# A float32 kernel: first weight unit in halves, attention stage reordered, TensorE passes on constants between the first heads

## The edit

The first unit is split in two halves, each with its own semaphore, and the first unit's products go over the first half of the contraction for both outputs before the second half. The constants are loaded in two parts (identity and eps first), the load of units 1 to 3 waits for `x`, and a square root table is loaded before `x` arrives. In attention, the transposes of the latents stand before the `mv` product; unit splits and copies are reordered; q's transposes no longer wait for k; all but two of the q and k transposes' copies go to VectorE; the heads start after four of the eight copies; TensorE makes passes on constants before and between the first three heads' steps and at the start; and the output product takes its units in the order (0,0), (1,0), (0,1), (1,1) of (column half, contraction half), with half of the transposes ahead of it.

```diff
+QK_BANKS = (5, 6, 7, 2, 0, 1, 3, 4)
+QK_OF_ACT = (4, 5)
...
-C_ID, C_TRI, C_STRI = 0, 128, 256
-C_MASK = 384
+C_ID, C_EPS, C_FIRST = 0, 128, 132
+C_TRI, C_STRI, C_MASK = C_FIRST, C_FIRST + 128, C_FIRST + 256
 C_MASKT = C_MASK + TRI
...
 C_IOTA = C_INV + HALF
-C_EPS = C_IOTA + TOPK
-C_END = C_EPS + 1
+C_END = C_IOTA + TOPK
...
-BUSY_BEFORE = {N_FFN1: 0, N_MIX: 3, N_FFN2: 3, N_SSD: 10}
+BUSY_BEFORE = {N_FFN1: 3, N_MIX: 3, N_FFN2: 3, N_SSD: 10}
 WHOLE_NO = {n: i for i, n in enumerate(BUSY_BEFORE)}
...
     for u in range(RING):
+        if u == 1:
+            sp.wait_ge(x_loaded[NT - 1], 16)
         load_unit(u, u)
...
     def load_units(first, end, stored=0):
...
-    loaded = RING
+    load_units(RING, A_FFN2 - 3)
+    load_units(A_FFN2 - 3, A_FFN2 - 2, 1)
+    load_units(A_FFN2 - 2, A_FFN2 - 1, -1)
+    loaded = A_FFN2 - 1
     for layer, first in enumerate((A_PLE0 + 1, A_PLE1 + 1)):
...
             act.wait_ge(lw_used, i * 12 + (SPLIT_UNITS[no - HIGHS] + 1))
+        if u == A_FFN1 and i == 0:
+            half = UNIT // 2
+            copy(w_hi[:, 0, 0:half], lw[:, 0, 0:half]).then_inc(first_hi, 1)
+            copy(w_hi[:, 0, half:], lw[:, 0, half:]).then_inc(hi_ready, 1)
+            return
         copy(w_hi[:, no % HIGHS, :], lw[:, u % RING, :]).then_inc(hi_ready, 1)
...
     def split(last):
...
     def norm(n, ahead=0):
         if n == N_FFN1:
+            act.wait_ge(warm_set, 1)
+            nc.scalar.activation(warm[:, 0:1], warm[:, 1:2], ACT.Sqrt)
             act.wait_ge(consts_loaded, 16)
...
-        for i in range(0, 4, 2):
+        def mqk_copy(i):
             multiplied(A_MIX + 3 + i + 1)
             copy(mqkT[:, 2 * i:2 * i + 2, :], bank[4 + i][:, :].rearrange("p (k s) -> p k s", s=S)).then_inc(mqk_act, 1)
-        split(A_MIX + 9)
+        mqk_copy(0)
         act.wait_ge(latent_act, 1)
...
                                      accum_out=lss[:, c, t:t + 1]).then_inc(lat_squared, 1)
+        split(A_MIX + 7)
         act.wait_ge(lat_mean, 1)
         nc.scalar.activation(lrt[:, :, :], lms[:, :, :], ACT.Sqrt).then_inc(lat_root, 1)
+        mqk_copy(2)
+        split(A_MIX + 9)
+        for i, n in enumerate((2, 2, 1)):
+            act.wait_ge(cT_done, i + 1)
+            copy(cT[0][:, 2 * i:2 * i + n, :], bank[2 + i][:, 0:n * S].rearrange("p (k s) -> p k s", s=S)).then_inc(cT_act, 1)
         multiplied(A_MIX + 9)
...
             copy(mv[:, t, :], bank[t][:, :]).then_inc(mv_act, 1)
-        for i, n in enumerate((2, 2, 1)):
-            act.wait_ge(cT_done, i + 1)
-            copy(cT[0][:, 2 * i:2 * i + n, :], bank[2 + i][:, 0:n * S].rearrange("p (k s) -> p k s", s=S)).then_inc(cT_act, 1)
         multiplied(A_MIX + 11)
...
                 copy(vv[:, t, 4 * c:4 * c + 4, :], src[:, :, NOPE:]).then_inc(kv_act, 1)
-        for i in range(0, 8, 2):
+        nc.scalar.activation(warm[:, N_MIX:N_MIX + 1], ident[:, 0:1], ACT.Exp)
+        for i in QK_OF_ACT:
             act.wait_ge(qkT_done, i + 1)
             dst = (qT, kT)[i // 4]
-            copy(dst[0:QK, 2 * (i % 4):2 * (i % 4) + 2, :], bank[i][0:QK, :].rearrange("p (h s) -> p h s", s=S)).then_inc(qkT_act, 1)
+            copy(dst[0:QK, 2 * (i % 4):2 * (i % 4) + 2, :], bank[QK_BANKS[i]][0:QK, :].rearrange("p (h s) -> p h s", s=S)).then_inc(qkT_act, 1)
...
         def exps_of(g):
...
             act.wait_ge(catT_done, b + 1)
-            copy(xT[0][:, 2 * b:2 * b + 2, :], bank[b][:, :].rearrange("p (k s) -> p k s", s=S)).then_inc(catT_act, 1)
+            copy(xT[0][:, 2 * b:2 * b + 2, :], bank[4 + b][:, :].rearrange("p (k s) -> p k s", s=S)).then_inc(catT_act, 1)
         split(A_FFN2 + AHEAD)
...
     def group_root(m, g):
...
-    act.dma_start(consts[:, :], consts_d).then_inc(consts_loaded, 16)
+    act.dma_start(consts[:, 0:C_FIRST], consts_d[:, 0:C_FIRST]).then_inc(consts_loaded, 16)
     act.dma_start(gain_col[:, :, :], gain_cols_d).then_inc(gain_col_loaded, 16)
     norm(N_FFN1, A_FFN1 + 1)
+    act.dma_start(consts[:, C_FIRST:], consts_d[:, C_FIRST:]).then_inc(others_loaded, 16)
     act.dma_start(pos_i[:, 0:S], pos_row.partition_broadcast(P)).then_inc(pos_loaded, 16)
...
+    def first_low(half):
+        dve.wait_ge((first_hi, hi_ready)[half], 1)
+        part = slice(half * (UNIT // 2), (half + 1) * (UNIT // 2))
+        V.tensor_tensor(w_lo[:, 0, part], lw[:, 0, part], w_hi[:, 0, part].bitcast(F32),
+                        ALU.subtract).then_inc((first_lo, lo_ready)[half], 1)
     def low_part(u, i=0):
...
         no = SPLIT_NO[u]
+        if u == A_FFN1 and i == 0:
+            first_low(1)
+            return
         dve.wait_ge(hi_ready, i * 12 + (no + 1))
...
                                        ALU.mult, ALU.mult).then_inc(normed, 1)
-        split(ahead)
+        if n != N_FFN1:
+            split(ahead)
         if n in T_OF:
             if n == N_FFN1:
+                first_low(0)
                 dve.wait_ge(gain_col_loaded, 16)
             for b in range(4):
+                if n == N_FFN1 and b == 2:
+                    split(ahead)
                 dve.wait_ge(xT_act, 4 * WHOLE_NO[n] + b + 1)
...
     def positions():
...
         V.tensor_copy(u1[:, 1, LATENT // 2:], bank[3][:, 0:LATENT // 2]).then_inc(latent_dve, 1)
-        for i in range(1, 4, 2):
+        def mqk_copy(i):
             multiplied(A_MIX + 3 + i + 1)
...
+        split(A_MIX + 6)
         dve.wait_ge(lat_squared, 4)
...
         V.tensor_scalar(lms[:, 1, :], lss[:, 1, :], 1.0 / KV_RANK, EPS, ALU.mult, ALU.add).then_inc(lat_mean, 1)
+        mqk_copy(1)
         dve.wait_ge(lat_root, 1)
...
                                    vecs[:, V_KVN:V_KVN + KV_RANK], ALU.mult, ALU.mult).then_inc(lat_normed, 1)
-        split(A_MIX + 11)
+        mqk_copy(3)
...
             low_of(cT, slice(2 * i, 2 * i + n), bank[2 + i][:, 0:n * S]).then_inc(cT_dve, 1)
+        split(A_MIX + 11)
...
         split(A_MIX + 14)
-        for i in range(1, 8, 2):
-            dve.wait_ge(qkT_done, i + 1)
-            dst = (qT, kT)[i // 4]
-            V.tensor_copy(dst[0:QK, 2 * (i % 4):2 * (i % 4) + 2, :], bank[i][0:QK, :].rearrange("p (h s) -> p h s", s=S)).then_inc(qkT_dve, 1)
+        for i in range(8):
+            if i not in QK_OF_ACT:
+                dve.wait_ge(qkT_done, i + 1)
+                dst = (qT, kT)[i // 4]
+                V.tensor_copy(dst[0:QK, 2 * (i % 4):2 * (i % 4) + 2, :],
+                              bank[QK_BANKS[i]][0:QK, :].rearrange("p (h s) -> p h s", s=S)).then_inc(qkT_dve, 1)
...
         def normalise(m):
...
             bias = mask
-            if g == 0:
-                dve.wait_ge(qkT_act, 4)
-                dve.wait_ge(qkT_dve, 4)
             if g >= HEADS:
...
                 normalise(0)
+        def cat_low(b):
+            dve.wait_ge(catT_act, b + 1)
+            low_of(xT, slice(2 * b, 2 * b + 2), bank[4 + b][:, :]).then_inc(catT_dve, 1)
+        for b in range(2):
+            cat_low(b)
         normalise(1)
-        for b in range(4):
-            dve.wait_ge(catT_act, b + 1)
-            low_of(xT, slice(2 * b, 2 * b + 2), bank[b][:, :]).then_inc(catT_dve, 1)
         split(A_MIX + 15)
-        multiplied(A_FFN2 - 2)
-        add_to_h([(4 + t, t, 0) for t in range(NT)], last=False)
-        add_last(E_MIX, A_FFN2, [(6 + t, t, BANK) for t in range(NT)])
+        for b in range(2, 4):
+            cat_low(b)
+        multiplied(A_FFN2 - 1)
+        add_to_h([(t, t, 0) for t in range(NT)], last=False)
+        add_last(E_MIX, A_FFN2, [(2 + t, t, BANK) for t in range(NT)])
...
     def group_mean(m, g):
...
+    V.memset(warm[:, :], 1.0).then_inc(warm_set, 1)
     norm(N_FFN1, A_FFN1 + 1)
...
         no = SPLIT_NO[u]
-        pe.wait_ge(lo_ready, i * 12 + (no + 1))
+        if u == A_FFN1 and i == 0:
+            pe.wait_ge(first_lo, 1)
+        else:
+            pe.wait_ge(lo_ready, i * 12 + (no + 1))
         return w_hi[:, no % HIGHS, :], w_lo[:, u % RING, :]
...
     def product(o, lhsT, rhs, start, stop, **more):
...
     def norm(n):
...
-        stay_busy(0, BUSY_BEFORE[n])
+        if n == N_FFN1:
+            for _ in range(2 * BUSY_BEFORE[n]):
+                mm(bank[0][:, 0:P], ident, ident, True, True)
+        else:
+            stay_busy(TURN_BANK if n == N_FFN2 else 0, BUSY_BEFORE[n])
         for t in range(NT):
...
                 w = [a.rearrange("p (k n) -> p k n", k=KD) for a in next_unit(u + g, i)]
-                for ft in range(2):
-                    for k in range(KD):
+                whole, halved = [range(KD)], [range(KD // 2), range(KD // 2, KD)]
+                for part, ft in ((part, ft) for part in (halved if (u, g) == (A_FFN1, 0) and j == 0 else whole) for ft in range(2)):
+                    for k in part:
                         if ft == 0:
                             arrived(k)
+                        if (u, j, g, ft, k) == (A_FFN1, 0, 0, 0, KD // 2):
+                            pe.wait_ge(lo_ready, 1)
```

(63 more changed lines are left out.)

## The program it belongs to

```python
x = x + FFN_RES * swiglu(rms_norm(x, ffn1_norm), ffn1_w_gate, ffn1_w_up, ffn1_w_down)
u = rms_norm(x, mix_norm) @ w_in
c_q, c_kv, k_rope, mq, mk, mv = jnp.split(u, cuts, axis=-1)
# 8 heads: q = rms_norm(c_q) @ w_uq, k and v from rms_norm(c_kv) @ w_ukv, rotary part, causal softmax
a_out = mla_attention(c_q, c_kv, k_rope, positions, mla_q_norm, mla_w_uq, mla_kv_norm, mla_w_ukv)
# 8 heads of 64: causal softmax of mq.mk / 8 - slope * |distance|, times mv
b_out = moba_attention(mq, mk, mv, positions)
x = x + jnp.concatenate([a_out, b_out], axis=-1) @ w_out
x = x + FFN_RES * swiglu(rms_norm(x, ffn2_norm), ffn2_w_gate, ffn2_w_up, ffn2_w_down)
return rms_norm(x, final_norm)   # then the second block, with its own final norm
```

## Baseline

| | before |
|---|---|
| time, median of 3 runs | 2419.77 us (2417.15 the lowest) |
| profiled execution, its time and its span | 2419.37 us, 2417.6 us |
| TensorE matmul busy | 2100.5 us, 87% of the span |
| VectorE busy | 1730.7 us, 72% |
| ScalarE busy | 786.6 us, 33% |
| TensorE matmul busy in 0 to 20 us | 6.79 us, granted clock 0.94 |
| in 260 to 280 us (v, q and kv products, first transposes) | 15.32 us |
| in 280 to 300 us (transposes, first heads) | 18.13 us, granted clock 0.91 |
| in 300 to 320 us (heads, output transposes) | 18.64 us |

### One profiled run, no edit

How to read it: one execution, slowest core, us unless ns; L and a number is a source line. 1 busy time by engine, 2 the same in 40 slices (tenths; PEclk the granted TensorE clock), 3 DMA queues, 4 the chain that set the end, 5 groups by cost and what they waited for, 6 DMA issues and landing times.

```text
span 2417.6 us, 26693 instructions
## 1 busy us (share of the span) xinstructions
PE 2100.5 (87%) x9134; PEld 1369.8 (57%) x9134; DVE 1730.7 (72%) x3722; ACT 786.6 (33%) x1463; POOL 584.6 (24%) x520
## 2 busy tenths in 40 slices
PE   7999899999999888887877778999887988887777
PEld 7998789989877444432322227977553442322224
DVE  5555665558766888878887866646878787878786
ACT  4334653346574221212111116334312221211114
POOL 0000000000101344444444330000334444444430
PEclk9999999999999999999999999999999999999999
DMA  6554325544325999999999994533899999999994
GB/s 249 189 182 171 135 95 185 189 176 165 126 99 195 421 419 420 414 417 407 408 419 414 406 400 176 192 139 139 343 419 420 410 409 419 410 418 419 404 420 187
DMA packets 101210, 726.82 MB, mean 301 GB/s; under 512 B 11616, under 2 KB 11744, under 8 KB 13280
## 3 DMA queue, kind: packets, MB, share of 16 engines
q0 software_dynamic: 74016, 539.00, 54.3%
q1 hardware_dynamic: 25200, 181.41, 20.7%
q10 hardware_dynamic: 1872, 4.88, 0.6%
HBM read 724.21 MB, written 1.05 MB: 300 GB/s over the span
## 4 chain that ended last, share of the span: by engine, by line
PE 23%; DMA 22%; DVE 14%; issue 12%; ACT 2%; POOL 1%; DVEq 0%; POOLq 0%; ACTq 0%; SPq 0%
PE bank L1901 22%; DMA arena<-in_uv,expert 22%; DVE arena L1783 3%; DVE arena L1832 2%; POOL arena L641 1%; DVE top_i L1734 1%; DVE arena L1756 1%; DVE arena L1726 1%; DVE top_i L1724 1%; DVE arena L1760 1%; DVE sel_i L1762 1%; DVE top_v L1729 0%; DVE top_v L1721 0%; DVE lw_rounded L1183 0%; DVE sel_s L1737 0%
## 5 line engine op out<-in xcount | busy, mean ns | idle before, releaser
L1901 PE MATMUL bank<-arena 128*128 128x512 f32 (+4 forms) x2416 | 1062.9, 572 | 257.0 <-DVE arena L1783 250.6
L1901 PEld LDWEIGHTS bank<-arena 128*128 128x128 f32 (+2 forms) x2416 | 413.1, 192 | 817.7 <-DVE arena L1783 522.8
L641 POOL DMA_INDIRECT arena<-in_uv,expert x512 | 573.8, 1121 | 1168.4 <-PE bank L1901 641.7
L1832 DVE SCALAR_TENSOR_TENSOR arena<-arena,xn 128x1024 f32<-128x1024 f32 x512 | 626.9, 1225 | 238.7 <-DMA arena<-in_uv,expert 219.9
L1183 DVE TENSOR_TENSOR lw_rounded<-lw,w_hi 128x2048 fp32r<-128x2048 f32 x169 | 389.4, 2306 | 220.7 <-ACT w_hi L692 217.6
L1090 ACT ACTIVATE act_h<-hid 128x1 f32<-128x1 f32 x512 | 103.6, 203 | 1040.1 <-DVE arena L1832 1039.7
L1901 PE MATMUL bank<-xT_hi,w_hi 128*128 128x256 f32 x1320 | 413.6, 313 | 4.4 <-DVE xT_lo L1224 4.4
L692 ACT ACTIVATE w_hi<-lw 128x2048 fp32r<-128x2048 f32 x169 | 323.3, 1915 | 257.1 <-PE bank L1901 230.9
L1901 PE MATMUL bank<-xT_hi,lw_rounded 128*128 128x256 f32 x1320 | 373.7, 283 | 0.0
L1901 PE MATMUL bank<-xT_lo,w_hi 128*128 128x256 f32 x1320 | 373.6, 283 | 0.0
L1901 PEld LDWEIGHTS bank<-xT_hi,w_hi 128*128 128x128 f32 x1320 | 252.6, 191 | 29.0 <-issue 25.9
(11 more groups left out here) (249 smaller groups left out, 1489.8 us busy)
## 6 DMA issues: line engine op xcount, KB each, us to landing
lw<-in_units SPq DMA_DIRECT2D x169, 1024.0 KB, 4.8
arena<-in_uv,expert POOLq DMA_INDIRECT x512, 12.5
wide<-in_wide POOLq DMA_DIRECT2D x2, 1024.0 KB, 11.4
gain<-in_gains ACTq DMA_DIRECT2D x4, 512.0 KB, 7.3
wide<-in_units SPq DMA_DIRECT2D x2, 1024.0 KB, 7.5
h<-in_x SPq DMA_DIRECT2D x2, 512.0 KB, 5.9
arena<-in_ret_consts ACTq DMA_DIRECT2D x1, 1024.0 KB, 4.8
out<-xn SPq DMA_DIRECT2D x2, 512.0 KB, 2.6
```

The lines of the kernel that those rows point to most:

```text
L641: nc.gpsimd.indirect_dma_start(out=rows_uv[:, slot, :], out_offset=None, in_=table, in_offset=bass.IndirectOffsetOnAxis(ap=expert[par][:, ...
L1832: V.scalar_tensor_tensor(rows_uv[:, slot, 0:D], rows_uv[:, slot, 0:D], 1.0, xn[:, tile, :], ALU.mult, ALU.mult, accum_out=hid[par][:, k:k ...
L1901: return nc.tensor.matmul(o, lhsT, rhs, start=start, stop=stop, **more)
```

## Forecast, written ahead of the run

TensorE, by what it waits for, was taken to set the end in the first 20 us and attention; 4.5 + 2.2 + 1.3 + 1.2 = 9.2 us off 2419.8, predicted 2410.5 us, range 2403 to 2417.

## Timing with the edit

About level: a run takes 0.28% less time than it did.

| | before | changed |
|---|---|---|
| median of 9 runs | 2420.16 us | 2412.97 us (2411.08 to 2415.69) |
| ratio to before | | 0.9972 (95% interval 0.9963 to 0.998) |
| span of the profiled execution | 2417.6 us | 2411.8 us |

The kernel became 7.2 us faster by the medians. One of the nine runs of before took 6504 us; it is left out of the ratio.

The account below looks back on a forecast made before the run.

Parts of the forecast that it names:

- The latents' idle time: Attention, ahead of the q product: with the latents' transposes ahead of the value product, TensorE's idle 2.23 us before 265.20 go.
- q's transposes that no longer wait for k: Attention: some 2.4 us idle before 279.80 ends, but VectorE's work and nine passes leave the first probabilities about 1.3 us earlier.
- The start: First 20 us: two table loads gone 2.56 us, low part halved about 1.15, smaller transfers perhaps 0.8; together 4.5 us.
- the two feed-forward stages around them keep it busy without a gap: Feed-forward stages around attention: TensorE has no gap there, so what is gained ahead of them carries to the end.
- The second unit: Start: the 4.5 us hold if this unit is ready; the risk was lateness because its load waits for x.
- The output product: End of attention: the idle 0.57 us goes and some of the transposes fill earlier gaps, 1.2 us.
- The way to the slower side: Start and attention: passes (about 4 us) on TensorE's path, late second unit, starving splits; about 2423 us, no separate chance.

## Looking back

### Why the prediction was right, and where a size was off

The prediction said that TensorE sets the end in the first 20 us and in the attention stage, that removed idle time carries to the end, and that the sum is 4.5 + 2.2 + 1.3 + 1.2 = 9.2 us. (Taken from 2419.8 this is 2410.6; the forecast said 2410.5.) Measured were 7.2 us by the medians (2420.16 to 2412.97) and 6.5 us at the mixer's norm; the mechanism held in the main, two terms were too large, and a third met its number with help that the forecast did not foresee.

**The main cause of the outcome** is idle time of TensorE taken out of two places, the start and attention. In attention, putting the latents' transposes back behind the value product lengthened the stage by 2.5 us, and letting q's transposes wait for k again added 1.1 us, after 1.5 us for a fall of the clock were taken off. By the medians the two edits cost more, 4.9 and a further 1.5 us. With the start undone and attention changed alone the kernel took 2415.88 us against 2420.13 before and 2412.97 with both. So attention is worth 4.2 us and the start 2.9 by the medians.

**The latents' idle time**, the 2.2 us that TensorE waited ahead of the q product, was forecast as 2.2 us: right, 2.5 by the run that puts it back.

**q's transposes that no longer wait for k, less the passes on constants and VectorE's splits and copies, forecast 1.3 us: right in sum, in part by luck.** With the 2.2 of the latents it is 3.5 forecast. In the two traces the q and k transposes come 4.73 us earlier counted from attention's norm, and from there to the first turn of probabilities it takes 1.34 us more (11.01 against 9.67), which leaves 3.4. The passes hold the first turn back as it said (4.0 us of TensorE's time); VectorE's six copies were done at 278.74 us, and VectorE then waited 0.90 us for the first scores behind the passes. What the prediction left out is the clock, on both sides. The trace of before had a granted clock of 0.50 within its q and k transposes, which took 5.33 us against 3.67 us for the same 32 at full clock in the kernel with both waits put back; this up to 1.7 us is part of the 3.4, and how often it happens is open. And it counted the passes as a cost only. In the one trace without them the first turn came 2.2 us sooner, at 281.14, but then the granted clock was 0.57 for 4 us, and the stage ended only 0.2 us earlier.

**The start** (the root's table loaded early, the first unit's low part halved, smaller early transfers) was forecast as 4.5 us: the term that was mis-sized; it measured 2.7 at attention's norm, and 2.9 by the medians. Two things took the rest in this trace, and a third in others. First, the chain ahead of the first product shrank by 3.8 us, not 4.5: the first square starts at 4.49 us instead of 7.45, but then ScalarE waits 1.61 us for the first unit's transfer. Second, the first product at 12.81 us fell into a low stretch of the clock, 26 products 0.21 us apart against 16 before (0.12 us apart at the full clock). Executions of the same start differ in this, so it belongs to the execution: the old start showed 16 and 27 such products, the new start 26, 16, 13, and in two traces none. With about the same number of them, the new start is ahead at attention's norm by 3.8 us (210.15 against 206.38) and 3.6 us (209.11 against 205.55). Third, when the start ran at full clock the gain was capped: the step that failed there is that "the two feed-forward stages around them keep it busy without a gap". In the three traces with a full-clock start TensorE waited 1.71, 2.58 and 2.76 us near 44 us for the sixth unit, whose high part stood behind the position angles on ScalarE. As an estimate, the old start at full clock would reach attention's norm at 209.11 - 16 x 0.09 = 207.7 us; the new start did at 206.06 us without the six early products on the identity and at 206.47 us without the passes at the first heads, both at full clock up to there, so the cap left 1.2 to 1.6 us. With the angles moved two rounds later, that high part ran 7.2 us earlier and TensorE had no wait; the kernel took 2411.72 us, not clear of the scatter of 2412.97, and this trace was at the lower clock for 13 products. The second unit, named as a risk, was not late: the trace has no idle time of TensorE between 12.81 us and the end of the stage.

On the variation of the start the Trainium skill, "TensorE: Matmul & The Clock Gate", Part 1 (What's actually happening), says that the number of slow products at a kernel's start is "run-variable". The traces agree: 26, 16, 13 and 0 with the same instructions.

**The output product**, whose transposes were to fill earlier gaps, was forecast as 1.2 us: mis-sized; it measured 0.2 (from the last turn of probabilities to the next norm 27.84 us against 28.06). The step counted transposes that move into gaps as gained. Only half of them moved; they still take TensorE's time, 1.03 us for the eight at 318.40, and the idle 0.57 us ahead of the old second batch became a new idle 0.45 us ahead of the first product.

**The way to the slower side** did not happen: the passes cost 0.2 us net in the one pair of traces, the second unit was not late, and no unit starved the attention stage.

### What to carry to other kernels

Idle time of the bounding engine is worth what the next wait leaves of it: of 2.4 us of idle time ahead of the q transposes 1.1 us arrived, of 2.2 us ahead of the q product 2.5. When a start is made earlier, look at what the following stage reads only a little before it is needed; here, in the traces that started at full clock, the sixth unit's slack was used up and a chain of small steps, off the path until then, became the wait. Passes meant to keep TensorE's clock up take time themselves (4.0 us here): count both, and compare a run without them. Look in the trace of before, too, for stretches at the lower clock: a forecast that takes its times from them can come true for another reason.

### What the runs showed of the hardware that was not expected

The clock sometimes fell behind short idle stretches. In the kernel with both waits put back it was 0.61 and 0.54 after 2.23 us of idle time, yet after the 2.23 us of the kernel before, and of the one with the latents alone put back, it stayed at 1.00 there. In the latter it was 0.50 from 46 to 48 us instead, shortly after the wait of 2.76 us that ended at 44.47:

```profile
44.00:46.00 2.00, 1.53 (x11) 1.53 (x12) 1.93 (x5) 2.00 (x2) 0.00 (x0) 0.91 0.95 401
46.00:48.00 2.00, 2.00 (x11) 2.00 (x10) 2.00 (x2) 0.17 (x1) 0.00 (x0) 0.50 0.00 0
```

The granted clock of a trace can miss a fall. In the kernel with the start undone it reads 1.00 while products are 0.21 us apart; the timeline of TensorE and the windows of that kernel:

```profile
16.81 0.42 PE L1930 MATMUL bank<-xT_lo,w_hi 128*128 128x256 f32 x1
17.02 0.42 PE L1930 MATMUL bank<-xT_hi,lw_rounded 128*128 128x256 f32 x1
```

```profile
18.00:20.00 2.00, 2.00 (x11) 2.00 (x10) 0.66 (x2) 1.91 (x2) 0.00 (x0) 1.00 0.97 358
```

Products 0.21 us apart are the lower level's rate (0.12 us at the full clock), whatever the clock column says. The Trainium skill, "TensorE: Matmul & The Clock Gate", Part 1 (Seeing it yourself), warns that the clock's trace events have been unreliable; this trace agrees, so durations of equal products are the better witness.
